# A two-layer decoder step on one core: LayerNorm between the layers by sums over partitions and token parts, weight and bias folded into the first one, layers written out

## The chip, the cores and the metric

One core of a Trainium2 chip runs the program. Its engines are TensorE (PE in the profile, its weight loads PEld), VectorE (DVE), ScalarE (ACT), GpSimd (POOL) and SyncE (SP, which here only issues transfers). Each works through its own queue in order; they wait for each other by semaphores. The metric is the device time of one execution in microseconds (us), and less is better.

## The reference, cut to what matters

1032 tokens (1024 of a prompt, 8 of a sample group) of width 1024 pass through a LayerNorm and two layers with the same structure. Each layer ends in a LayerNorm, so there are three of them:

```python
def layer_norm(x, g, b):
    mu = jnp.mean(xf, -1, keepdims=True)
    var = jnp.mean(jnp.square(xf - mu), -1, keepdims=True)
    return ((xf - mu) * lax.rsqrt(var + NORM_EPS) * g + b).astype(x.dtype)

hp = layer_norm(x_prompt, ln_in_g, ln_in_b)
for i in range(DEPTH):                     # trunk_layer:
    pv, pg, c_q, c_kv, k_r, ag, mg_pool, mg_attn = split_in(x @ w_in)
...
    sub = (sigmoid(mg_pool) * b_pool + sigmoid(mg_attn) * b_attn) @ w_out
    r = DN_ALPHA * x + sub + sigmoid(x @ ple_gate) * (p_i @ ple_proj)
    return layer_norm(r, ln_g, ln_b), ...
```

All arithmetic is to be that of 32-bit floats.

## The kernel before, in words

Activations lie feature by token: `MR`, `XH` and the like hold [128 partitions, 8 feature tiles, 1032 tokens]. Each 32-bit operand of a product is split into a high part (rounded to the matmul's format) and a low part (the rest), and a product is three matmuls: high by high, low by high, high by low. A *unit* (lines 550 to 564) is one tile of 128 output features for all tokens: for each of the input tiles it runs the three products over three thirds of 344 tokens, into three of PSUM's eight banks. Units alternate between banks 0 to 2 and 3 to 5. With eight input tiles a unit is 72 matmuls.

Weights are streamed. `SLABS` lists the slabs in the order of use; SP loads each in pieces of up to four tiles into a ring of four slots (lines 361 to 366), GpSimd splits a piece into `WH` and `WL` (lines 474 to 484), TensorE gives the slot back after its last use (`w_used`).

All engines run one loop over the two layers (`Fori(0, DEPTH)`), with smaller loops inside; waits in it are on values that hold the layer's number. A layer runs: the latent and gate units, four pairs of attention heads, the sample group's attention, the pooling mixer, the merging units, the gate and projection units, and last eight output units (`B_J`). After an output unit VectorE adds its banks to the feature tile of `MR` (line 1577).

The norm is computed token by row, by the helpers `stats` on VectorE (lines 1207 to 1236), `norm` on ScalarE (930 to 942) and `gain` on GpSimd (486 to 491), a tile of 128 tokens at a time, nine tiles. VectorE takes the statistics of a tile, ScalarE the root, VectorE its reciprocal and the shift, ScalarE normalises the row into `HT`, GpSimd multiplies by the weight, VectorE adds the bias. VectorE works on tile t's statistics, the scale of tile t - 1 and the bias of tile t - 3 in one step of its queue:

```python
own.need(stat)
v.bn_aggr(MV[0:n, p, :], STAT[0:n, p, :, :]...).then_inc(mv_done, 1)
...
if t >= 3:
    dve.wait_ge(ht_mul, TT * rnd + u + 1)
    v.tensor_tensor(HT[0:n, u, :], HT[0:n, u, :], BB[0:n, :], ALU.add).then_inc(ht_ready, 1)
```

For the first norm the input comes as rows. At a layer's beginning TensorE turns `HT` into features by 72 transpositions (lines 705 to 717), ScalarE copies the high part into `XH` (line 952), VectorE makes the low part `XL` (line 1254), and the first unit waits for all of it. At a layer's end TensorE turns `MR` into rows (lines 903 to 910), with three pairs of banks in turn: from tile 3 on a tile waits for the normalisation of the tile three before. The last norm's rows go to the output (line 459). SP loads weight and bias as broadcast rows for each norm (lines 375, 377, 454, 455) and the rope table after the last low part (lines 385, 386).

## Time and profile before

| | us |
|---|---|
| median of 3 runs | 2119.88 |
| lowest and highest | 2116.18, 2120.24 |
| the profiled execution | 2114.16 |
| its span, first to last instruction | 2112.3 |
| of it: until the first matmul of a unit | 60.18 |
| last matmul of layer 0 to first unit of layer 1 | 52.80 |
| after the last matmul of layer 1 | 39.50 |

The profile is of one execution, some microseconds below the runs without it. A busy TensorE is one that has matmuls in flight; the engines' shares are averages over stages with different limits, so the stretches are read one by one.

### The profile page before, as it was taken

To read this page: it belongs to the slowest core of one execution; us is meant where nothing else is said; L and a number is where in the kernel's file an instruction comes from. 1 tells how busy PE (TensorE), PEld (TensorE's weight loads), DVE (VectorE), ACT (ScalarE), POOL (GpSimd) and SP (SyncE) were. 2 spreads that over 40 slices of the span, in tenths; PEclk is the share of its full clock that TensorE was granted. 3 is DMA by queue.
4 is the path that set the end of the run, shared out by engine and by line. 5 is a ranking of instruction groups with operands and counts; after the bars stand their busy time and mean duration, and the time that the engine had idled before them with its cause. 6 is when DMAs were issued, how large, how long until landed. Compare 5 with 4: busy or idle time off the path is not lost.

```text
span 2112.3 us, 33982 instructions
## 1 busy us (share of the span) xinstructions
PE 1932.2 (91%) x12492; PEld 1836.6 (87%) x12492; DVE 895.1 (42%) x1502; ACT 518.2 (25%) x921; POOL 773.7 (37%) x769
## 2 busy tenths in 40 slices
PE   1998999999989999999869989999899899999995
PEld 1997888888789999999859978888878899999994
DVE  7234666663265112421263546666612821142206
ACT  3122444442121001110031334444412110020002
POOL 5332343342244333443253333344212533344434
PEclk9999999999989999999969999999999999999997
DMA  3114122045602221111101141022472132211121
GB/s 123 56 46 144 40 64 65 29 163 184 217 26 95 66 75 44 48 47 46 50 27 46 42 159 58 27 68 90 154 259 87 39 106 65 70 43 45 51 61 80
DMA packets 91239, 169.16 MB, mean 80 GB/s; under 512 B 11670, under 2 KB 36518, under 8 KB 90444
## 3 DMA queue, kind: packets, MB, share of 16 engines
q1 hardware_dynamic: 74528, 137.51, 21.0%
q10 hardware_dynamic: 16572, 29.89, 3.8%
q8 instruction: 76, 1.25, 0.2%
q14 instruction: 63, 0.52, 0.1%
HBM read 143.82 MB, written 24.00 MB: 79 GB/s over the span
## 4 chain that ended last, share of the span: by engine, by line
PE 70%; DVE 11%; issue 8%; ACT 7%; ACTq 1%; DMA 1%; POOL 1%; DVEq 0%; SPq 0%; POOLq 0%
PE PS L561 52%; PE PS L654 5%; PE PS L582 4%; DVE MX L1391 3%; ACT PB L1085 2%; ACT PTH L928 2%; PE PS L639 2%; PE PS L674 1%; DVE PS L1390 1%; PE PS L714 1%; PE PS L615 1%; PE PS L698 1%; DMA PLR<-in_ple 1%; DVE STAT L1217 1%; ACT FST L928 1%
## 5 line engine op out<-in xcount | busy, mean ns | idle before, releaser
L481 POOL CAST WH<-RAW 128x512 fp32r<-128x512 f32 (+3 forms) x296 | 194.6, 657 | 906.3 <-DMA RAW<-in_wstream 906.3
L483 POOL TENSOR_TENSOR WL<-RAW,WH 128x512 fp32r<-128x512 f32 (+3 forms) x296 | 377.6, 1276 | 23.8
L561 PE MATMUL PS<-XH,WH 128*128 128x344 f32 x1440 | 312.2, 325 | 14.5 <-DVEq L1499 11.0
L561 PE MATMUL PS<-XL,WH 128*128 128x344 f32 x1440 | 308.6, 323 | 0.0
L561 PE MATMUL PS<-XH,WL 128*128 128x344 f32 x1440 | 308.6, 323 | 0.0
L561 PEld LDWEIGHTS PS<-XH,WH 128*128 128x128 f32 x1440 | 245.3, 191 | 17.9 <-issue 12.9
L561 PEld LDWEIGHTS PS<-XH,WL 128*128 128x128 f32 x1440 | 244.8, 190 | 0.0
L561 PEld LDWEIGHTS PS<-XL,WH 128*128 128x128 f32 x1440 | 244.6, 190 | 0.0
L504 POOL TENSOR_SCALAR PB<-PB,RC 128x128 f32<-128x128 f32 (+7 forms) x128 | 95.8, 748 | 328.0 <-DVE RC L1373 328.0
L582 PE MATMUL PS<-XH,WH 128*128 128x344 f32 x384 | 127.4, 332 | 30.3 <-ACT FST L928 30.3
L1085 ACT ACTIVATE PB<-PS,NB 128x128 f32<-128x128 f32 (+7 forms) x128 | 94.9, 741 | 188.9 <-DVE NB L1392 188.0
L582 PE MATMUL PS<-XL,WH 128*128 128x344 f32 x384 | 124.2, 323 | 0.0
L582 PE MATMUL PS<-XH,WL 128*128 128x344 f32 x384 | 123.6, 322 | 0.0
L1547 DVE TENSOR_TENSOR SGP<-PS,SGP 128x1032 f32<-128x1032 f32 x16 | 19.7, 1233 | 234.4 <-PE PS L561 234.4
L582 PEld LDWEIGHTS PS<-XH,WH 128*128 128x128 f32 x384 | 72.5, 189 | 42.5 <-ACT FST L928 41.7
L1379 DVE TENSOR_TENSOR PTL<-PS,PTH 128x512 fp32r<-128x512 f32 (+3 forms) x128 | 75.7, 592 | 69.9 <-ACT PTH L928 68.9
L1391 DVE TENSOR_REDUCE MX<-PS 128x1 f32<-128x128 f32 (+7 forms) x128 | 97.0, 758 | 4.4
L491 POOL TENSOR_TENSOR HT<-HT,GB 128x1024 f32<-128x1024 f32 (+1 forms) x27 | 70.2, 2616 | 75.4 <-ACT HT L941 63.2
L928 ACT ACTIVATE PTH<-PS 128x512 fp32r<-128x512 f32 (+1 forms) x192 | 86.7, 487 | 32.7 <-PE PS L615 32.5
L1577 DVE TENSOR_TENSOR MR<-PS,MR 128x1032 f32 x16 | 19.7, 1233 | 155.0 <-PE PS L561 155.0
L604 PE MATMUL PS<-KH,QH 128*128 128x512 f32 (+1 forms) x192 | 75.0, 391 | 8.8 <-DVEq L1352 8.8
L561 PE MATMUL PS<-ML,WH 128*128 128x344 f32 x384 | 81.3, 320 | 0.0
(227 smaller groups left out, 3743.6 us busy)
## 6 DMA issues: line engine op xcount, KB each, us to landing
RAW<-in_wstream SPq DMA_DIRECT2D x232, 256.0 KB, 2.7
PAGES<-in_pages SPq DMA_DIRECT2D x128, 320.0 KB, 5.0
spill_g<-FST ACTq DMA_DIRECT2D x48, 172.0 KB, 1.9
SGL<-spill_g ACTq DMA_DIRECT2D x16, 516.0 KB, 4.6
spill_v<-VSTG ACTq DMA_DIRECT2D x16, 512.0 KB, 2.8
VSP<-spill_v SPq DMA_DIRECT2D x8, 1024.0 KB, 5.5
out_y_all<-HT SPq DMA_DIRECT2D x8, 512.0 KB
RAW<-in_wstream SPq DMA_DIRECT2D x24, 128.0 KB, 2.1
```

The costliest lines, as they stand in the source:

```text
L481: pool.tensor_copy(WH[:, slot, 0:size], RAW[:, slot, 0:size]).then_inc(w_high[slot], 1)
L483: pool.tensor_tensor(WL[:, slot, 0:size], RAW[:, slot, 0:size], f(WH[:, slot, 0:size]), ALU.subtract).then_inc(w_split[slot], 1)
L491: pool.tensor_tensor(HT[0:n, t, :], HT[0:n, t, :], GB[0:n, :], ALU.mult).then_inc(ht_mul, 1)
L504: pool.tensor_scalar(PB[:, n % 2, 0:keys], PB[:, n % 2, 0:keys], RC[:, n:n + 1], 1.0, ALU.mult, ALU.mult).then_inc(nm_done, 1)
L561: last = nc.tensor.matmul(PS[:, 3 * par + c, 0:CH], w[:, slot, at], x(k)[:, c * CH:(c + 1) * CH], start=(k == 0 and n == 0), stop=(k == kt ...
L582: last = nc.tensor.matmul(PS[:, FILL_BANK, 0:CH], w[:, slot, (k % 4) * P:(k % 4 + 1) * P], x[:, k, c * CH:(c + 1) * CH], start=(step == 0) ...
L604: last = nc.tensor.matmul(score_banks(n)[:, c:c + w], q[:, h, j * P:(j + 1) * P], k[:, h, c:c + w], start=(m == 0), stop=(m == 2))
L654: last = nc.tensor.matmul(PS[:, PV_BANKS[chunk % 2], 0:CH], w[:, slot, (k % 4) * P:(k % 4 + 1) * P], x[:, k, c * CH:(c + 1) * CH], start=( ...
L928: return nc.scalar.activation(dst, src, ACT.Copy)
L1085: nc.scalar.activation(PB[:, n % 2, 0:keys], score_banks(n)[:, 0:keys], ACT.Exp, bias=NB[:, n:n + 1], scale=SCALE, accum_out=SUM[:, n:n + ...
L1379: v.tensor_tensor(PTL[:, 0:w, c0:c0 + P], PS[:, 6, 0:w * P].rearrange("p (k c) -> p k c", c=P), f(PTH[:, 0:w, c0:c0 + P]), ALU.subtract).t ...
L1391: own(v.tensor_reduce(MX[:, n:n + 1], row[:, 0:(j + 1) * P], AX_X, ALU.max))
```

## The change

The two layers are written out in the program: the loop over layers becomes plain Python, so waits are on constants. The inner loops stay, except that over the output units. The first slab is loaded in two pieces of four tiles in place of four of two.

**First norm.** Weight and bias come as a small tile (`LNR`, 32 rows), which TensorE turns once into `LNC` (a column per feature tile). Rows are normalised without them, turned three tiles at a time into the eight banks (bank k holds feature tile k), and ScalarE applies scale and bias per partition on the way to `MR`, then copies the high part in halves of four feature tiles; VectorE makes the low parts. The tokens go in three parts: 384, 384 and 264 (`SPANS`).

**First two units of each layer** run in token thirds (`chunk`): both units for the first third, then the second, then the third, each third when its low parts are there.

**Norm between the layers.** No transposition: a shift (mean of feature tile 0's partitions) is subtracted from all of `MR`; squares (ScalarE) and their sums (VectorE) are gathered under the output units; the last two output units run in the three token parts, and sums over the partitions by a matrix of ones give mean and variance for a part, on all partitions at once. VectorE subtracts the mean, takes the reciprocal of the root over the whole part, and multiplies; ScalarE applies weight and bias.

**Last norm.** By rows as before, in `YT`; the last two output units run in token parts too, a part's three tiles are turned after the next part's products, into two pairs of banks; a normalisation is two activations of 512.

```diff
-SLABS = ([("c", KQ, KD, 4, 1)] + [("c", n, KD, 2, 1) for n in (*range(KQ + 1, KQ + KC + 1), *range(KQ))]
+SLABS = ([("c", n, KD, 2, 1) for n in (*range(KQ, KQ + KC + 1), *range(KQ))]
...
             x_load(0)
+            sp.dma_start(IDENT[:], ident).then_inc(ln_in, 16)
+            for a, src in enumerate((lng, lnb)):
+                sp.dma_start(LNR[2 * KD * a:2 * KD * (a + 1), :], ...).then_inc(ln_in, 16)
             x_load(1)
-            sp.dma_start(GB[:], lng[0:1, :].to_broadcast([P, D_MODEL])).then_inc(gb_in, 16)
...
-            with sp.Fori(0, DEPTH) as l:
+            for l in range(DEPTH):
                 slab(l, 0)
                 slab(l, 1)
-                sp.wait_ge(xl_done, TT * l + TT)
+                sp.wait_ge(xl_ready, 6 * l + 6)
                 sp.dma_start(TAB[:], table).then_inc(tab_in, 16)
...
+            def chunk(l, s0, xh, xl, c, cut, ready=None, done=None):
+                w, kt = cut[c].stop - cut[c].start, SLABS[s0][2]
+                for s in (s0, s0 + 1):
+                    par, tiles = par_of(s), piece_tiles(s)
...
+                        if ready is not None:
+                            pe.wait_ge(xl_ready, ready + 2 * c + j + 1)
+                        for k in range(tiles * j, tiles * (j + 1)):
+                            for n, (wt, x) in enumerate(((WH, xh), (WH, xl), (WL, xh))):
+                                last = nc.tensor.matmul(PS[:, 3 * par + c, 0:w], wt[:, slot, at], x(k)[:, cut[c]], ...)
+                        if c == 2:
+                            last.then_inc(w_used[slot], 1)
...
+            for t in range(TT):
+                n = tok(t)[1]
+                g, b = divmod(t, 3)
+                pe.wait_ge(hn_done, t + 1)
+                for k in range(KD):
+                    if g >= 1 and b == 0:
+                        pe.wait_ge(h_ready, KD * (g - 1) + k + 1)
+                    last = nc.tensor.transpose(PS[:, k, b * P:b * P + n], HT[0:n, t, k * P:(k + 1) * P], ...)
+            pe.wait_ge(h_ready, 3 * KD)
+            for l in range(DEPTH):
...
+                for c in range(3):
+                    chunk(l, 0, rows(XH), rows(XL), c, THIRDS, ready=6 * l)
+                for s in range(2, B_G):
...
+                def moments(c):
+                    pe.wait_ge(xc_ready, 6 * l + 2 * c + 2)
+                    pe.wait_ge(shift_ready, 3 * l + 3)
+                    pe.wait_ge(qa_done, 5 * l + 5)
...
+                    for n, x in enumerate((SA[:, SPANS[c]], MR[:, KD - 2, SPANS[c]], MR[:, KD - 1, SPANS[c]])):
+                        last = nc.tensor.matmul(PS[:, 6, 0:WIDTHS[c]], ONES[:], x, start=(n == 0), stop=(n == 2))
+                    last.then_inc(mean_done, 1)
+                    pe.wait_ge(lsq_ready, 6 * l + 2 * c + 2)
+                    for n, x in enumerate((QA[:, SPANS[c]], SQT[:, 0, SPANS[c]], SQT[:, 1, SPANS[c]])):
+                        last = nc.tensor.matmul(PS[:, 7, 0:WIDTHS[c]], ONES[:], x, start=(n == 0), stop=(n == 2))
+                    last.then_inc(var_done, 1)
+                def turned(c):
+                    pe.wait_ge(xc_ready, 6 * l + 2 * c + 2)
+                    for t in range(3 * c, 3 * c + 3):
+                        if t >= 2:
+                            pe.wait_ge(hn_done, TT + t - 1)
...
+                for m in range(KD - 2):
+                    unit(l, B_J + m, rows(MH), rows(ML), between=shift if l < LAST and m == 1 else None)
+                after = moments if l < LAST else turned
+                for c in range(3):
+                    chunk(l, B_J + KD - 2, rows(MH), rows(ML), c, SPANS, done=ck_done)
+                    if c >= 1:
+                        after(c - 1)
+                after(2)
...
+            def affine(r, c, src, ready):                            # ScalarE
+                for h in range(2):
+                    for k in range(4 * h, 4 * h + 4):
+                        ready(k)
+                        nc.scalar.activation(MR[:, k, SPANS[c]], src(k), ACT.Identity, bias=LNC[:, 1, r, k:k + 1],
+                                             scale=LNC[:, 0, r, k:k + 1]).then_inc(h_ready, 1)
+                    copy(XH[:, 4 * h:4 * h + 4, SPANS[c]], MR[:, 4 * h:4 * h + 4, SPANS[c]]).then_inc(hx_ready, 1)
...
+                last_squares(0)                                      # ScalarE, between the layers
+                for c in range(3):
+                    act.wait_ge(mean_done, 3 * l + c + 1)
+                    nc.scalar.activation(DV[:, SPANS[c]], PS[:, 6, 0:WIDTHS[c]], ACT.Identity, scale=1.0 / D_MODEL)...
+                    nc.scalar.activation(D2[:, SPANS[c]], PS[:, 6, 0:WIDTHS[c]], ACT.Square, scale=1.0 / D_MODEL)...
+                    act.wait_ge(vr_ready, 3 * l + c + 1)
+                    nc.scalar.activation(RV[:, SPANS[c]], RV[:, SPANS[c]], ACT.Sqrt, bias=EPSC[:]).then_inc(root_ready, 1)
+                    if c < 2:
+                        last_squares(c + 1)
+                    affine(l + 1, c, ...)
...
+                    if m == 1:                                       # VectorE, under the output units
+                        for n in range(KD):
+                            v.tensor_tensor(MR[:, n, :], MR[:, n, :], CB[:], ALU.subtract).then_inc(sb_done, 1)
...
+                last_tiles(0)                                        # VectorE, between the layers
+                for c in range(3):
+                    less_mean(c, 0)
+                    v.scalar_tensor_tensor(out=RV[:, SPANS[c]], in0=PS[:, 7, 0:WIDTHS[c]], ...).then_inc(vr_ready, 1)
+                    less_mean(c, 1)
+                    dve.wait_ge(root_ready, 3 * l + c + 1)
+                    scale = own.step(v.reciprocal(RV[:, SPANS[c]], RV[:, SPANS[c]]))
+                    if c < 2:
+                        last_tiles(c + 1)
+                    for h in range(2):
+                        v.tensor_tensor(row, row, RV[:, SPANS[c]]..., ALU.mult).then_inc(z_ready, 1)
+                    low_half(l + 1, c, 0)
+                    low_half(l + 1, c, 1)
```

`last_tiles(c)` adds a part's two accumulators to `MR`; `less_mean` subtracts the mean from half the feature tiles of a part; `low_half` makes half a part's low values; `last_squares` squares the last two feature tiles of a part. In the first norm VectorE calls `low_half` for part 0 after the statistics of tile 6, for part 1 after the step of tile 9, for part 2 after the last step; ScalarE calls `affine` for a part after normalising tiles 3, 6 and 8. In the last norm VectorE calls `last_tiles` before tiles 0, 3 and 6.

## Rows read from the trace of the kernel before

**Rows 1.** The page: its head, part 1 (busy time), part 2 (granted clock), part 4 (the chain).

```profile
span 2112.3 us, 33982 instructions
...
PE 1932.2 (91%) x12492; PEld 1836.6 (87%) x12492; DVE 895.1 (42%) x1502; ACT 518.2 (25%) x921; POOL 773.7 (37%) x769
...
PEclk9999999999989999999969999999999999999997
...
PE 70%; DVE 11%; issue 8%; ACT 7%; ACTq 1%; DMA 1%; POOL 1%; DVEq 0%; SPq 0%; POOLq 0%
```

**Rows 2.** Busy time by stretch; columns: stretch, us, each engine, clock, DMA, GB/s.

```profile
0.00:60.18 60.18, 12.42 (x73) 10.42 (x73) 45.14 (x68) 22.40 (x28) 29.97 (x23) 1.00 0.29 108
...
60.18:84.00 23.82, 23.82 (x141) 23.82 (x142) 0.00 (x0) 1.96 (x2) 9.26 (x10) 0.93 0.25 79
...
673.00:1042.00 369.00, 368.87 (x2340) 368.58 (x2338) 80.48 (x62) 32.02 (x31) 130.78 (x133) 1.00 0.19 57
...
1041.80:1094.60 52.80, 25.88 (x145) 20.76 (x144) 44.24 (x65) 20.89 (x27) 29.58 (x17) 0.68 0.01 4
...
2072.80:2112.30 39.50, 13.51 (x72) 10.46 (x72) 34.06 (x55) 12.58 (x18) 23.36 (x9) 0.62 0.27 107
```

**Rows 3.** Timeline of the start: start us, us, instruction [idle before <-releaser].

```profile
11.95 0.69 DVE L1216 BATCH_NORM_STATS2 STAT<-HT 128x6 f32<-128x512 f32 x1 [1.28 <-DMA HT<-in_x_all]
...
60.18 0.74 PE L561 MATMUL PS<-XH,WH 128*128 128x344 f32 x3 [1.34 <-DVE XL L1254]
...
64.99 3.18 SPq L365 DMA_DIRECT2D RAW<-in_wstream  x2
...
68.53 1.29 POOL L483 TENSOR_TENSOR WL<-RAW,WH 128x512 fp32r<-128x512 f32 x1
```

**Rows 4.** Groups of instructions, shapes apart: busy us, mean ns, idle before.

```profile
L1235 DVE TENSOR_TENSOR HT<-HT,BB 128x1024 f32<-128x1024 f32 x24 | 53.8, 2250 | 2.0 <-POOL HT L491 2.0
...
L941 ACT ACTIVATE HT<-PS,NM,RS 128x1024 f32<-128x1024 f32 x16 | 19.0, 1185 | 0.0
...
L928 ACT ACTIVATE QH<-QRAW 128x1032 fp32r<-128x1032 f32 x16 | 17.1, 1068 | 62.4 <-DVEq L1353 62.4
...
L928 ACT ACTIVATE PTH<-PS 128x384 fp32r<-128x384 f32 x32 | 15.7, 491 | 3.5 <-PE PS L615 3.3
...
L1357 DVE TENSOR_TENSOR QL<-QRAW,QH 128x1032 fp32r<-128x1032 f32 x8 | 9.9, 1235 | 7.0 <-ACT QH L928 7.0
...
L1295 DVE RECIPROCAL RT<-RT 128x1032 f32<-128x1032 f32 x4 | 26.4, 6598 | 0.3
```

**Rows 5.** Timeline of TensorE, two sums by ones between two units.

```profile
107.25 1.32 PE L725 MATMUL PS<-SQ,ONES 128*128 128x344 f32 x4
...
108.14 0.91 PE L561 MATMUL PS<-XH,WH 128*128 128x344 f32 x3
```

**Rows 6.** Timeline of the last normalisation.

```profile
2080.08 1.09 PE L908 MATMUL PS<-IDENT,MR 128*128 128x128 f32 x8 [2.93 <-ACT HT L941]
...
2085.78 0.69 DVE L1216 BATCH_NORM_STATS2 STAT<-PS 128x6 f32<-128x512 f32 x1
...
2087.67 1.19 ACT L941 ACTIVATE HT<-PS,NM,RS 128x1024 f32<-128x1024 f32 x1
...
2088.91 1.97 PE L908 MATMUL PS<-IDENT,MR 128*128 128x128 f32 x8 [2.60 <-ACT HT L941]
...
2089.07 0.68 DVE L1216 BATCH_NORM_STATS2 STAT<-PS 128x6 f32<-128x512 f32 x1
...
2098.94 0.68 DVE L1216 BATCH_NORM_STATS2 STAT<-PS 8x6 f32<-8x512 f32 x1
```

**Rows 7.** The page, part 3: an instruction queue; packets, MB, share.

```profile
q8 instruction: 76, 1.25, 0.2%
```

**Rows 8.** Timeline where layer 1 begins.

```profile
1068.62 1.57 PEld L714 LDWEIGHTS PS<-IDENT,HT 128*128 128x128 f32 x8 [2.73 <-issue]
...
1074.35 1.94 ACT L928 ACTIVATE XH<-PS 128x1024 fp32r<-128x1024 f32 x2 [1.45 <-issue]
```

More of the change, by code:

```diff
@@ L21 @@
 X_LOADS = ((0, 1), (1, 3), (3, 5), (5, TT))
+WIDTHS = (3 * P, 3 * P, T - 6 * P)
+SPANS = [slice(3 * P * c, 3 * P * c + w) for c, w in enumerate(WIDTHS)]
+THIRDS = [slice(c * CH, (c + 1) * CH) for c in range(3)]
+LAST = DEPTH - 1
 POOL_WINDOWS = (2, 4, 8, 16)
@@ L536, in _ @@
                         split(l, B_I + c, i, 8)
-                with pool.Fori(0, KD // 2) as i:
-                    for c in range(2):
-                        split(l, B_J + c, i, 2)
-                for t in range(TT):
-                    gain(l + 1, t)
+                for m in range(KD):
+                    split(l, B_J + m)
+            for t in range(TT):
+                gain(t)
         @block.tensor
@@ L546, in _, with unit @@
                 pe.sem_inc(w_used[slot], 1)
-            pe.wait_ge(const_in, 16 * 5)
+            pe.wait_ge(ln_in, 16 * 3)
             pe.wait_ge(ones_done, 2)
-            def unit(l, s, xh, xl, i=0, per=0):
+            def chunk(l, s0, xh, xl, c, cut, ready=None, done=None):
+                w, kt = cut[c].stop - cut[c].start, SLABS[s0][2]
+                for s in (s0, s0 + 1):
+                    par, tiles = par_of(s), piece_tiles(s)
+                    if c == 0:
+                        pe.wait_ge(unit_free[par], q_of(l, s) + 1)
+                    for j in range(SLABS[s][3]):
+                        slot, q = piece_of(l, s, j)
+                        if c == 0:
+                            pe.wait_ge(w_split[slot], q + 1)
+                        if ready is not None:
+                            pe.wait_ge(xl_ready, ready + 2 * c + j + 1)
+                        for k in range(tiles * j, tiles * (j + 1)):
+                            at = slice((k - tiles * j) * P, (k - tiles * j + 1) * P)
+                            for n, (wt, x) in enumerate(((WH, xh), (WH, xl), (WL, xh))):
+                                last = nc.tensor.matmul(PS[:, 3 * par + c, 0:w], wt[:, slot, at], x(k)[:, cut[c]],
+                                                        start=(k == 0 and n == 0), stop=(k == kt - 1 and n == 2))
+                        if c == 2:
+                            last.then_inc(w_used[slot], 1)
+                    if c < 2 and done is not None:
+                        last.then_inc(done, 1)
+            def unit(l, s, xh, xl, i=0, per=0, between=None):
                 par, kt, tiles = par_of(s), SLABS[s][2], piece_tiles(s)
@@ L564, in unit @@
                     last.then_inc(w_used[slot], 1)
+                    if between is not None:
+                        between(j)
             def rows(tensor, base=0):
@@ L1205, in _, with steps, stats @@
             v = nc.vector
-            def stats(rnd, src, wait):
-                own = Chain(dve, own_v["ln"], 2 * TT, rnd)
+            counted = [0]
+            def steps(per):
+                counted[0] += per
+                return Chain(dve, own_v, per, 0, counted[0] - per)
+            def stats(rnd, src, wait, bias=None, after=None):
+                own = steps(2 * TT)
                 for t in range(TT + 3):
@@ L1345, in _ @@
                     r = l * PAIRS + i
-                    own = Chain(dve, own_v["q"], 4, r)
+                    own = steps(4)
                     for h in range(2):
@@ new lines, in _, with last_tiles @@
+                own.end()
+                def last_tiles(c):
+                    if l < LAST:
+                        dve.wait_ge(sb_done, KD * l + KD)
+                    for n in range(2):
+                        if c < 2:
+                            dve.wait_ge(ck_done, 4 * l + 2 * c + n + 1)
+                        else:
+                            products(dve, l, B_J + KD - 2 + n)
+                        row = MR[:, KD - 2 + n, SPANS[c]]
+                        v.tensor_tensor(row, PS[:, 3 * n + c, 0:WIDTHS[c]], row, ALU.add).then_inc(xc_ready, 1)
+                    if c == 2:
+                        dve.wait_ge(xc_ready, 6 * l + 6)
+                        dve.sem_inc(unit_free[0], 1)
+                        dve.sem_inc(unit_free[1], 1)
@@ L1582, in _slabs @@
+                own.end()
 def _slabs(w):
```

291 lines of the change are left out of this document (191 added, 100 removed).

## The prediction, made before the changed kernel ran

> **What bounds the kernel now.** I read the page first: TensorE is busy 91% of the span, and 8% of the chain that ended last is "issue", waits that nothing in the profile explains [rows 1]. The granted clock is at its upper level (2.4 GHz) almost throughout and dips in the middle and at the end [rows 1]. The busy times by stretch then show where TensorE lacks work [rows 2]: the start (60.18 us, 12.4 us of TensorE), the change of layer (52.80 us from the last matmul of layer 0 to the first of layer 1), and the end (39.50 us after the last matmul). In between it is full: 2340 matmuls of 344 columns in 369 us, 0.158 us each. So only these three gaps, 152 us together, are to be had. In each, VectorE is the busiest engine (45.1, 44.2, 34.1 us), partly because the addition of the bias, x24 at 2.25 us, sits on it [rows 4].
>
> Profiled execution: 2114.16 us around a span of 2112.3; the timed runs have a median of 2119.88, 5.7 us more. I sum against the first and shift the result to the second.
>
> **Prices.** ScalarE: 1024 elements with a scale and a bias per partition out of PSUM take 1.185 us, a copy of 384 takes 0.491 and of 1032 from SBUF 1.068 [rows 4]. So an element costs 0.83 ns, the scaled form 0.33 us more than that and 0.37 from SBUF; neighbours overlap by 0.1. I take 0.55 us for 384 columns from PSUM, 0.59 from SBUF, 0.45 and 0.49 for 264, 1.45 for a copy of 4x384, 1.05 for 4x264. VectorE: 1032 elements take 1.235 us [rows 4], 1536 then 1.8 and 1056 1.3; its reciprocal costs 6.4 ns an element (6.598 us for 1032), so 2.45 us for 384 and 1.7 for 264 [rows 4]. A sum by ones over 344 columns is two records; four of them run from 107.25 to 108.14, 0.445 us a sum [rows 5], so 0.5 for 384 and 0.34 for 264.
>
> **A, the start.** Gone: the gain on GpSimd, the bias on VectorE, two broadcast loads. New: three small loads ahead of the second input load, one transposition of the constants, 24 scaled activations and six copies on ScalarE, six half-width subtractions on VectorE. Statistics of tile 3 begin when its load lands, 11.95 [rows 3]. A step of VectorE without the bias is some 1.75 us, and ScalarE normalises a tile 1.9 us into the step after its own (2085.78 to 2087.67 [rows 6]): tile 3 at 15.5 to 16.8, as the normalisation is now two activations, 1.4 us a tile in place of 1.2. ScalarE then works in program order: part 0 is 8 x 0.55 + 2 x 1.45 + two short waits = 7.5 us, ending at 24.3; tiles 4 and 5, 2.8 us; a wait to 30.0, because VectorE does two low halves (3.6 us) ahead of tile 7's statistics, behind which ScalarE stands; tile 6 to 31.5; part 1 to 39.0; tiles 7 and 8 to 42; the activations of part 2, with one copy between, 8 x 0.45 + 1.05 + 0.2, to 46.8. TensorE waits there for all 24 activations before its first unit, since their transposed tiles fill PSUM. First unit at 46.8 instead of 60.18 [rows 3]: **13.4 us gained**. Ends: if VectorE's waits vanish 42, if ScalarE's pieces run a quarter longer 52, so 8 to 18. The first two units, cut in token parts, keep their 24.4 us (144 matmuls, the slow first microseconds included [rows 2]). Their four weight pieces come free only in the third part: slot 0 at 65.6. From a free slot at 64.99 to its split at 69.82 takes 4.8 us [rows 3], so 70.4, ahead of the need at 71.2: no cost. SP's load of the table and everything queued behind it wait for the last low half, about 49, earlier than that slot.
>
> **B, the change of layer.** Let S be the end of the sixth output unit. Before: two units 22.7, gap 52.8, two units 24.4: 99.9 us. Gone: 144 transpositions, the token-wise statistics, gain and bias. After: three sums for the shift, 1.35 us between pieces of unit 1. VectorE then subtracts it from eight tiles, some 14 us against a unit of 11.4; it catches up by unit 3 (about 4 us a unit) and the accumulator banks are read first, so this is hidden; without that cover it would cost 14 us.
> Two token parts take 96 matmuls of 0.176, 16.8 us: call their end T. The third part follows the sums of part 0, three for the mean and three for the squares, and is over before T+10; it is the only TensorE work above the normalisation. The rest is a chain of VectorE and ScalarE. Part 0: mean copied at T+2.1, half the mean subtracted 1.8, variance 0.55, other half 1.8, reciprocal 2.45, additions of the next part 0.95, first product 1.8: T+11.6. ScalarE: four activations and a copy, 3.9 us, twice: T+15.5 and T+19.4; the low halves follow, T+17.3 and T+21.2. Part 1 stands behind them on both queues: first product T+30.5, ScalarE T+34.4 and T+38.3, last low half T+40.1. Part 2, 264 wide: product T+46.1, ScalarE T+49.2 and T+52.3, low halves T+50.5 and T+53.6. TensorE holds the next layer's first part behind the sums of part 2, which need additions that VectorE makes at T+28.7: start T+32.5, two parts to T+49.5, then the third waits for T+53.6 and three quarters of it, 5.7 us, for T+59.3. Sum: 1.35 + 16.8 + 59.3 = 77.5, **22.4 us gained**. Ends: a fifth either way on the 59.3, so 10 to 34. The table load of the square root falls in an idle stretch.
>
> **C, the end.** Before: 22.7 + 39.5 = 62.2 us from S. After: part 0 begins at T, 8.9 us earlier relative to S than its first transposition now, but only two PSUM slots turn where there were three. Now a step is 3.29 us (2085.78 to 2089.07 [rows 6]), bound by VectorE. With two slots the transpositions of a tile wait for the normalisation of the tile two before, which VectorE releases one step later: 1.85 us after a step's start, then ScalarE 1.4, then the transpositions. These take 1.09 us at 2080.08 with the clock at its upper level, 1.97 at 2088.91 [rows 6] where the stretch's mean is 0.62 [rows 2]. So a step is 4.45 us soon after matmuls and 5.3 later. Tiles 0 to 2 from T+1.2, the third part held back until T+7.1, tile 3 at T+14.15, tile 4 T+18.6, tile 5 T+23.9; VectorE finishes its step and adds part 2 (T+28.2), tile 6 at T+30.3, 7 at T+35.6, 8 at T+40.9; the tail as now, 2098.94 to 2112.3 [rows 6], 13.4 + 0.25. End: T+54.5 = S+71.3, **9.1 us lost**. Ends: at 3.3 us a step 1.6 lost, with slower halves 11. The clock decides part of this. The Trainium skill (TensorE: Matmul & The Clock Gate, Why this matters for your kernels) says that pauses between bursts put the clock at half: it speaks against this part of the change, and its sum is the 9.1; with the clock up throughout it would be 5.7.
>
> **D, layers written out.** Register arithmetic in front of waits and the jump back go. At the layer's start TensorE shows 2.73 and ScalarE 1.45 us of issue [rows 8], but inside the gap B replaces. Elsewhere no row shows the registers; bounds: nothing excludes a loss of 4 us, and a sixteenth of the chain's issue (8% of 2112 [rows 1]) is 10. I take **3 gained**, nearer zero, since TensorE is full there.
>
> Sum: -13.4 - 22.4 + 9.1 - 3 = -29.7; 2114.16 becomes 2084.5, on the median **2090**.
>
> **Rivals.**
> 1. The end keeps its pace: the two slots hide behind VectorE's 3.3 us. -37.2, 2083. Against it: the two slots' chain is longer by its own rows. 0.12.
> 2. The parts do not overlap: the next layer's first part starts only after the last low half, T+53.6 + 24.5 = T+78.1, B gains 3.6. That is also the case in which the change does not do what its title says, a normalisation under the units. For it: only the 5.8 us third part covers anything, and VectorE's queue is in order. Against: the waits count by part. -10.9, 2109. 0.13.
> 3. Jumps and registers cost more than rows show, D is 10: -36.7, 2083. The issue share speaks for it, the full TensorE against. 0.10. The Trainium skill (Runtime: NRT & Kernel Launch, Instruction fetch mechanics) says that a taken branch breaks prefetch; no run here shows what the outer jump costs alone.
> 4. Slower: straight code starves an engine. 76 instruction packets on one queue [rows 7]; if each made TensorE wait, it decides from 0.4 us a packet (29.7 / 76), and 0.5 us gives 2128. The wait of 1.45 us at a jump [rows 8] would be enough. Against: 33982 executed instructions [rows 1] do not grow, and the full stretch has no such pause [rows 2]. 0.04.
>
> No change at all 0.03; forecast 0.58.
>
> **Numbers.** Own range, errors of A 5, B 8, C 5 and D 7 together 13: 2077 to 2103; with rival 2 and the low ones 2074 to 2108. A measurement tells 0.2%, 4 us, from no change. Faster: forecast, rivals 1 to 3, 0.93 less a margin: 0.92; same 0.03; slower 0.05.
>
> **What would show it.** First unit near 47; at the change of layer a gap of some 23 us between T+10 and T+32, reciprocals of 2.4 us; in layer 1 the third part of units 0 and 1 waiting for VectorE; at the end steps of 4.4 to 5.3 us between statistics with transpositions released by ScalarE. Wrong if the first unit starts after 55, the second layer's third unit comes later than 90 us after S, or the last steps stay near 3.3.

## The result, and the profile after

The changed kernel takes 2100.28 us (median of 6 runs, 2094.56 to 2104.23), the kernel before beside it 2117.09: ratio 0.9916, 95% interval 0.9902 to 0.993, or 16.8 us faster. The forecast was a gain of 29.7 us, 12.9 more than measured; 2100.28 lies inside its own range (2077 to 2103), near the upper end. The profiled execution took 2100.76 us around a span of 2099.0, so the two spans shown differ by 13.3 us.

The page of the changed kernel, its head and parts 1, 2 and 4, against [rows 1]:

```profile
span 2099.0 us, 31419 instructions
...
PE 1934.7 (92%) x12391; PEld 1834.4 (87%) x12391; DVE 896.2 (43%) x1478; ACT 549.7 (26%) x987; POOL 725.3 (35%) x743
...
PEclk7999999998989999999989999999999999999996
...
PE 69%; DVE 13%; ACT 10%; issue 3%; DMA 2%; ACTq 1%; POOL 1%; DVEq 0%; SPq 0%; POOLq 0%
```

The share of "issue" fell from 8% to 3%, some 100 us of the chain, while the span fell by 13: most of what was booked as issue is now booked as an engine's work. One subtraction of VectorE shows it (`MXL`, 128x1032): the chain of before books it at 616.58 as 0.07 us of VectorE and 1.08 of issue, that of the changed kernel run again books it at 600.95 as 1.54 us of VectorE. That share was no store of time.

Busy time by stretch (us, PE, PEld, DVE, ACT, POOL, clock, DMA share, GB/s), against [rows 2]:

```profile
0.00:48.54 48.54, 18.58 (x74) 13.37 (x74) 22.65 (x51) 35.80 (x58) 7.80 (x14) 0.74 0.34 123
48.54:74.00 25.46, 25.46 (x145) 25.46 (x146) 1.99 (x6) 3.02 (x3) 1.91 (x2) 0.88 0.17 47
1014.10:1031.20 17.10, 17.02 (x98) 16.70 (x97) 6.07 (x6) 2.12 (x3) 3.40 (x2) 1.00 0.06 17
1031.20:1063.60 32.40, 17.40 (x81) 12.94 (x80) 26.30 (x18) 15.16 (x24) 11.83 (x8) 0.76 0.12 33
1063.60:1091.60 28.00, 24.94 (x149) 23.75 (x149) 13.10 (x12) 16.05 (x24) 2.04 (x3) 0.98 0.15 47
2044.10:2099.00 54.90, 21.03 (x122) 17.91 (x120) 28.49 (x58) 14.66 (x27) 21.85 (x9) 0.63 0.19 77
```

The start ends at 48.54 instead of 60.18 and ScalarE (35.80 us) has taken VectorE's place as its busiest engine. At the change of layer TensorE now works in all three stretches; of the 18.1 us that it still idles there, 15.0 are in the middle one. The end is 54.90 us from the end of the second token part's products, at a clock of 0.63.

To see where the time goes between these places, I took the start of TensorE's first product with a given tile as a landmark, and the differences between landmarks, for eight executions (two of each kernel unchanged, four of the experiments below). "Start" runs from 0 to layer 0's first sum of squares; "change" from the first output unit of layer 0 to layer 1's first sum of squares; "end" from layer 1's first output unit to the end of the span. "Middle" is everything between, in a layer (layer 0 / layer 1), and the four columns before it are pieces of it: from the absorbed queries to the first sample scores; from the end of the sample group's values to the first mixer product; the mixer, to the first merging unit; from there to the first product with `PMH`.

| execution | start | queries | to mixer | mixer | to PMH | middle | change | end |
|---|---|---|---|---|---|---|---|---|
| before | 107.25 | 10.70 / 9.18 | 23.60 / 21.97 | 38.95 / 39.71 | 20.14 / 19.67 | 843.63 / 840.13 | 190.79 | 130.50 |
| before again | 107.83 | 10.73 / 9.15 | 21.92 / 21.97 | 41.60 / 38.70 | 19.24 / 20.08 | 844.45 / 839.01 | 190.68 | 130.53 |
| e1, layers out | 108.44 | 9.17 / 9.19 | 21.98 / 21.93 | 41.82 / 41.49 | 20.76 / 18.97 | 843.74 / 840.66 | 190.84 | 130.62 |
| e2, ring moved | 109.92 | 9.19 / 13.47 | 21.95 / 23.61 | 41.48 / 42.40 | 19.24 / 19.09 | 838.13 / 849.00 | 189.96 | 130.59 |
| after | 96.69 | 13.45 / 10.73 | 23.61 / 21.92 | 42.51 / 41.51 | 19.24 / 21.46 | 847.34 / 844.79 | 170.38 | 139.80 |
| after again | 96.23 | 9.18 / 10.71 | 21.96 / 23.61 | 41.56 / 42.28 | 18.98 / 21.70 | 841.33 / 847.39 | 170.35 | 138.90 |
| e3, three slots | 94.99 | 10.72 / 10.71 | 23.61 / 23.61 | 42.42 / 38.57 | 20.10 / 21.63 | 846.37 / 844.38 | 170.35 | 133.11 |
| e4, old end | 95.59 | 9.16 / 9.16 | 21.98 / 21.98 | 42.37 / 42.40 | 19.94 / 20.94 | 843.31 / 844.34 | 170.32 | 130.84 |

Change and end repeat within a microsecond for one program text. The middle does not: it moves by several microseconds from one execution to the next, in steps (9.2, 10.7 or 13.5 for the queries; 22.0 or 23.6 to the mixer, once 20.4, in e7). By means over the upper four rows and the lower four, the start gave 12.5 us, the change of layer 20.2, the end (after and after again) took 8.8, and the middles took 5.1 (2.1 in layer 0, 3.0 in layer 1): 18.8 us in all, beside 16.8 by the medians.

### The profile page after: what moved, and what is told of

Same layout as the page of the kernel before. It is cut to its first block, busy times and chain, and to the rows that moved or that the text cites. A ratio compares the mean times of both kernels' runs of the same rounds, so it can differ in the third digit from the quotient of the medians.

```text
span 2099.0 us, 31419 instructions
## 1 busy us (share of the span) xinstructions
PE 1934.7 (92%) x12391; PEld 1834.4 (87%) x12391; DVE 896.2 (43%) x1478; ACT 549.7 (26%) x987; POOL 725.3 (35%) x743
## 3 DMA queue, kind: packets, MB, share of 16 engines
q1 hardware_dynamic: 73440, 135.43, 20.8%
## 4 chain that ended last, share of the span: by engine, by line
PE 69%; DVE 13%; ACT 10%; issue 3%; DMA 2%; ACTq 1%; POOL 1%; DVEq 0%; SPq 0%; POOLq 0%
PE PS L603 49%; PE PS L698 5%; PE PS L626 4%; DVE MX L1537 3%; PE PS L585 3%; ACT PB L1181 2%; ACT PTH L1009 2%; DVE PTL L1525 2%; PE PS L683 2%; ACT MR L1035 1%; PE PS L718 1%; PE PS L659 1%; DMA PLR<-in_ple 1%; DVE PS L1536 1%; PE PS L742 1%
## 5 line engine op out<-in xcount | busy, mean ns | idle before, releaser
L603 PE MATMUL PS<-XH,WH 128*128 128x344 f32 x1344 | 291.1, 325 | 16.6 <-DVEq L1645 15.6
L603 PE MATMUL PS<-XL,WH 128*128 128x344 f32 x1344 | 288.1, 323 | 0.0
L603 PE MATMUL PS<-XH,WL 128*128 128x344 f32 x1344 | 287.3, 322 | 0.0
L603 PEld LDWEIGHTS PS<-XH,WH 128*128 128x128 f32 x1344 | 228.6, 191 | 20.2 <-DVEq L1645 16.7
L603 PEld LDWEIGHTS PS<-XH,WL 128*128 128x128 f32 x1344 | 228.2, 190 | 0.0
L603 PEld LDWEIGHTS PS<-XL,WH 128*128 128x128 f32 x1344 | 228.1, 190 | 0.0
L626 PE MATMUL PS<-XH,WH 128*128 128x344 f32 x384 | 127.9, 333 | 28.9 <-ACT FST L1009 28.9
L626 PE MATMUL PS<-XL,WH 128*128 128x344 f32 x384 | 124.8, 325 | 0.0
L626 PE MATMUL PS<-XH,WL 128*128 128x344 f32 x384 | 124.0, 323 | 0.0
L626 PEld LDWEIGHTS PS<-XH,WH 128*128 128x128 f32 x384 | 73.0, 190 | 40.9 <-ACT FST L1009 40.2
L683 PE MATMUL PS<-PTH,VSP 128*128 128x256 f32 x320 | 75.9, 273 | 3.6 <-DVE PTL L1529 3.5
L1709 DVE TENSOR_TENSOR SGA<-PS,SGA 128x1032 f32<-128x1032 f32 x16 | 19.7, 1231 | 135.0 <-PE PS L603 135.0
L683 PE MATMUL PS<-PTL,VSP 128*128 128x256 f32 x320 | 74.3, 279 | 0.0
```

Source lines behind the costliest of these rows:

```text
L603: last = nc.tensor.matmul(PS[:, 3 * par + c, 0:CH], w[:, slot, at], x(k)[:, c * CH:(c + 1) * CH], start=(k == 0 and n == 0), stop=(k == kt ...
L626: last = nc.tensor.matmul(PS[:, FILL_BANK, 0:CH], w[:, slot, (k % 4) * P:(k % 4 + 1) * P], x[:, k, c * CH:(c + 1) * CH], start=(step == 0) ...
L683: last = nc.tensor.matmul(PS[:, o_bank(g), lo:2 * P], VSP[:, kb, h * P:(h + 1) * P], pt[:, kb, lo:2 * P], start=(kb == 0 and m == 0), stop ...
```

## The experiments

My theory after seeing the result: A, B and C came out about as worked out, and the miss lies in the middles, which the change hardly touches. I expected that writing out the layers gains there by itself, and that the changed kernel loses this gain again by small shifts of time. Against it stood that the written-out layers cost time (rival 1 of e1) or are worth nothing (its rival 2), that the moved ring makes the loss (e2), and, later, that chance does (e10, e11).

**Layers written out alone (e1), and with the ring moved (e2).** In e2 a piece's slot also counts from the whole stream, as in the changed kernel.

```diff
-            with pe.Fori(0, DEPTH) as l:        # and on the four other engines
+            for l in range(DEPTH):
--- e2 besides
-SLABS = ([("c", KQ, KD, 4, 1)] + [("c", n, KD, 2, 1) for n in (*range(KQ + 1, KQ + KC + 1), *range(KQ))]
+SLABS = ([("c", n, KD, 2, 1) for n in (*range(KQ, KQ + KC + 1), *range(KQ))]
```

> The kernel before with nothing but its loop over the two layers written out. Theory (the straight code itself gains, and the changed kernel loses the gain in stages that the change does not touch, by small shifts of time): 3 to 8 us faster than before, and the stretch from the first layer's third unit to its sixth output unit 3 to 4 us shorter in each layer. Rival 1 (straight code costs, by the fetching of instructions or by waits): 3 to 8 us slower, with the mixer's stretch longer than before's 27.65 us. Rival 2 (registers and jumps cost nothing): within 2 us of before.

> The kernel before with its layers written out, and the first slab in two pieces of four tiles in place of four of two, so that every later piece lies two slots on in the ring, as in the changed kernel. If the place in the ring makes the loss in the middle of the layers: 5 us or more slower than with the layers written out alone, and the mixer's stretch near 30 us. If it does not: within 2 us of the layers written out alone.

e1: ratio 1.0009 (0.9985 to 1.0033); e2: 1.0006 (0.9988 to 1.0023). Writing out the layers gains nothing that can be measured: executed instructions fall from 33982 to 31828 and the chain's issue from 8% to 5%, and the time stays. The interval of e1 runs from 3 us faster to 7 us slower, so my theory's gain of 3 to 8 us is out but for its lower edge, and its middles (843.74 and 840.66) are not 3 to 4 us shorter either; a loss of some microseconds is not excluded. The ring's place makes no difference that these two runs show.

One column of the table speaks for a loss. With the loop (before, before again) the mixer took 39.7 us on the mean of four layers, at most 41.60; with the layers written out (the other six rows) it took 41.5 to 42.5 in 11 of 12 layers and 38.57 in one. That would be some 2 us a layer. Two executions of the loop are few, so this is a sign and not shown, and its reason stays open.

**Both kernels once more, unchanged (e10, e11).**

> The kernel before, unchanged, for another execution. If the stages in the middle of a layer take one of several times by chance: the stretch from the absorbed queries to the first sample scores (10.70 and 9.18 us), from the sample scores' end to the first mixer product (23.60 and 21.97) or from there to the first merging unit (38.95 and 39.71) differs in this execution by over 1 us, while the start (107.25 us to the sums of squares) and the change of layer (190.79 us from the first output unit to those sums) stay within 1.5 and 0.5 us. If the program sets them: all stay within 0.5 us.

> The changed kernel, unchanged, for another execution. If chance sets the stages in the middle: the stretch from the absorbed queries to the first sample scores (13.45 and 10.73 us) takes another of 9.2, 10.7 and 13.5 in at least one layer, the mixer's (42.51 and 41.51) moves by over 1 us in at least one, and the change of layer stays within 0.5 us of 170.38. If the changed program sets them: all within 0.5 us.

In each of the two, pieces of the middle moved as the theory of chance asks (before, 2114.29 us: 23.60 to 21.92 and 38.95 to 41.60; after, 2095.98 us: 13.45 to 9.18 in layer 0 and 21.92 to 23.61 in layer 1), while change and start held. Only the mixer of the changed kernel moved by less than the 1 us that I had asked for (0.95 and 0.77). Two mechanisms are seen in the timelines.

First, VectorE and GpSimd. Where a subtraction with two inputs from SBUF on either engine overlaps one on the other, the later one stretches. The timeline (start us, us, instruction [idle before <- what ended it]) of before at the mixer's second low half, then that of after, then after again:

```profile
616.58 1.23 DVE L1504 TENSOR_TENSOR MXL<-MXF,MXH 128x1032 fp32r<-128x1032 f32 x1 [0.15 <-DVE SPGB L1498]
616.65 3.45 POOL L530 TENSOR_TENSOR OGL<-OT,OGH 128x1032 fp32r<-128x1032 f32 x1
```

```profile
606.67 2.41 POOL L550 TENSOR_TENSOR OGL<-OT,OGH 128x1032 fp32r<-128x1032 f32 x1
...
606.72 3.45 DVE L1650 TENSOR_TENSOR MXL<-MXF,MXH 128x1032 fp32r<-128x1032 f32 x1
```

```profile
600.95 1.54 DVE L1650 TENSOR_TENSOR MXL<-MXF,MXH 128x1032 fp32r<-128x1032 f32 x1
...
601.36 3.42 POOL L550 TENSOR_TENSOR OGL<-OT,OGH 128x1032 fp32r<-128x1032 f32 x1
```

VectorE was ahead by 0.07 us in before and behind by 0.05 in after, and that cost it 2.2 us on the path. The mixer as a whole gains less when this pair comes out the other way: in after again VectorE's next subtraction (`PML`) and the sum behind it (`SUMA`) took 1.60 and 2.27 us, where after had 1.23 each, and its mixer is 0.95 us shorter. The Trainium skill (SBUF — State Buffer, Who interferes with whom) says that issue order decides which of the two engines blocks; these three pairs agree.

Second, TensorE's clock. Before the absorbed queries TensorE waits 1.8 us; the timeline of after, then of after again:

```profile
479.77 0.36 PE L683 MATMUL PS<-PTH,VSP 128*128 128x256 f32 x1 [1.77 <-DVE PTL L1529]
...
482.22 6.99 PE L858 MATMUL PS<-QSF,UKT 64*128 64x8 f32 x32
```

```profile
480.90 0.36 PE L683 MATMUL PS<-PTH,VSP 128*128 128x256 f32 x1 [1.78 <-DVE PTL L1529]
...
482.90 3.74 PE L858 MATMUL PS<-QSF,UKT 64*128 64x8 f32 x32
```

The same wait and the same 32 products, 6.99 or 3.74 us: the granted clock in after was 0.50 (1.2 GHz) from 482.29 to 489.21. In after again it fell too, but only behind these products: the next ones take 0.49 us each from 487.02 to 489.88, and 0.32 from 490.41. The steps on the way to the mixer are of this kind as well: in after TensorE is busy throughout that stretch in both layers, 23.61 us at a mean clock of 0.71 and 21.92 at 0.77. In the twelve executions without e8's edit the queries took 9.2 us in 13 of 24 layers, 10.7 in 9 and 13.5 in 2.

**The clock kept up (e8; e12 with the edits of e9).**

```diff
                     pe.wait_ge(fill_free, 6 * r + 6)
+                    if i == PAIRS - 1:
+                        for n in range(12):
+                            nc.tensor.transpose(PS[:, FILL_BANK, 0:P], IDENT[:], IDENT[:])
```

> The changed kernel with 12 transpositions of the identity into a free bank in the wait of TensorE (1.77 us) ahead of the last product of the prompt's attention. They add nothing to the result. If that wait is what makes the clock fall, and the place at which it falls makes the stretch from the absorbed queries to the first sample scores 13.45 us in layer 0 and 10.73 in layer 1 of the changed kernel in place of 9.17: both stretches at 9.2 or less, up to 6 us gained in the profiled execution. If the clock falls for another reason (the small products of 8 columns themselves): the stretch still takes one of 9.2, 10.7, 13.5, and the time is as of the changed kernel within 3 us.

> The third pair of banks, the later halves, and the 12 transpositions in TensorE's wait before the absorbed queries. If those keep the clock up: the stretch from the absorbed queries to the first sample scores 9.2 us or less in both layers again, and 0 to 3 us under the run with two edits. If the two stretches of 9.15 were chance: one of them at 10.7 or 13.5, and the time within 3 us of the run with two edits.

e8: 2095.2 us, ratio 0.9904 (0.9881 to 0.9926), the two stretches 9.15 and 9.16. But e12: 10.71 and 10.70 with the wait filled, and 0.9839 (0.9816 to 0.9862), as e9. TensorE in layer 0 of e12:

```profile
480.41 1.47 PE L850 MATMUL PS<-IDENT 128*128 128x128 f32 x12
482.20 0.36 PE L683 MATMUL PS<-PTH,VSP 128*128 128x256 f32 x1 [0.31 <-issue]
...
484.19 4.27 PE L861 MATMUL PS<-QSF,UKT 64*128 64x8 f32 x32
...
488.85 0.49 PE L698 MATMUL PS<-XL,WH 128*128 128x344 f32 x1
```

Of the wait 0.31 us is left, and the clock falls all the same (0.49 us a product at 488.85). So filling the wait does not keep the clock up. e8's two values prove nothing, as 13 of 24 layers have them without the edit, and its time is that of the changed kernel within the intervals. What does decide stays open.

**The end: a third pair of banks (e3), and the old end (e4).**

```diff
-            return (6, 8, 1) if t % 2 == 0 else (0, 4, 3)
+            return (0, 4, 3) if t in (1, 4, 7) else (1, 5, 3) if t in (3, 6) else (6, 8, 1)
...
-                        if t >= 2:
-                            pe.wait_ge(hn_done, TT + t - 1)
+                        if t == 2:
+                            pe.wait_ge(hn_done, TT + 1)
+                        if t >= 4:
+                            pe.wait_ge(hn_done, TT + t - 2)
--- e4 instead: in the last layer units 6 and 7 whole, nine tiles turned behind them as before the change
+                        pe.wait_ge(hn_done, TT + t - 2)          # t >= 3
+                        nc.tensor.transpose(PS[0:n, 2 * ((t + 1) % 3) + k // 4, ...], MR[:, k, c0:c0 + n], IDENT[:])
```

> The changed kernel with a third pair of PSUM banks (1 and 4, free once part 1 has been added) in the turn of the last norm from its fourth tile on. If the two slots make the loss at the end (forecast: steps of 4.45 to 5.3 us in place of 3.29): steps of 3.3 to 3.6 us from tile 4 on, the end 5 to 8 us earlier than in the changed kernel, ratio to the kernel before near 0.989. If VectorE or the clock makes it: under 2 us, ratio 0.991 to 0.992.

> The changed kernel with the end of the last layer undone: its last two output units whole, then the transpositions of the kernel before with three pairs of banks. If the end is the loss that the forecast made it, 9.1 us: ratio to the kernel before 0.987 to 0.988, and 39 to 40 us from the last matmul to the end as before. If the token parts pay there: slower than the changed kernel, ratio over 0.993.

e3: 2089.92 us, 0.9874 (0.9849 to 0.9899); e4: 2090.97, 0.9882 (0.9864 to 0.9901). Both beat the changed kernel. The end falls from 139.80 to 133.11 and 130.84 us: e4 returns 9.0 us, e3 6.7. From the last product of a unit to the end e4 takes 39.8 us, as before. So by these executions the old end is still 2.2 us shorter than the third pair of banks, and the token parts did not pay at the end. Transpositions of the last norm, after (T is 2044.15):

```profile
2058.18 1.03 PE L980 MATMUL PS<-IDENT,MR 128*128 128x128 f32 x8
...
2062.51 1.97 PE L980 MATMUL PS<-IDENT,MR 128*128 128x128 f32 x8 [3.29 <-ACT YT L1024]
...
2067.76 1.97 PE L980 MATMUL PS<-IDENT,MR 128*128 128x128 f32 x8 [3.29 <-ACT YT L1024]
...
2073.26 1.97 PE L980 MATMUL PS<-IDENT,MR 128*128 128x128 f32 x8 [3.52 <-DVE MR L1763]
...
2078.52 1.97 PE L980 MATMUL PS<-IDENT,MR 128*128 128x128 f32 x8 [3.29 <-ACT YT L1024]
...
2083.78 1.87 PE L980 MATMUL PS<-IDENT,MR 128*8 128x128 f32 x8 [3.29 <-ACT YT L1024]
```

and in e3 (T is 2041.04):

```profile
2059.39 1.09 PE L982 MATMUL PS<-IDENT,MR 128*128 128x128 f32 x8 [2.42 <-ACT YT L1026]
...
2066.93 3.68 PE L982 MATMUL PS<-IDENT,MR 128*128 128x128 f32 x16 [6.44 <-DVE MR L1765]
...
2072.19 1.87 PE L982 MATMUL PS<-IDENT,MR 128*8 128x128 f32 x8 [1.59 <-ACT YT L1026]
```

VectorE in e3:

```profile
2057.67 1.22 DVE L1783 TENSOR_TENSOR YT<-YT,BB 128x1024 f32<-128x1024 f32 x1
...
2060.33 2.58 DVE L1783 TENSOR_TENSOR YT<-YT,BB 128x1024 f32<-128x1024 f32 x1
```

The six lines of after are tiles 3 to 8. With two pairs a tile from tile 5 on is turned 5.25 to 5.5 us after the last, on the release of ScalarE (`YT`) except for tile 6, the first of part 2; with three, two tiles go at once (6 and 7 at 2066.93) and the last is turned at T+31.2 in place of T+39.6. What then holds part 2 back is VectorE's addition (6.44 us before 2066.93), so the steps average 3.9 us (statistics of tile 3 at 2056.14, of tile 8 at 2075.63), not the 3.3 to 3.6 I expected. VectorE comes to it late: its addition of the bias, 1.22 us alone, takes 2.58 where GpSimd's multiplication of 2.35 us has begun before it (at 2059.48).

**The middle: the third input later (e5), `OGL` last (e6), with three slots (e7).**

```diff
--- e5: ScalarE; on VectorE PLL likewise, ahead of the last pair of merging units
-                act.wait_ge(ple_in, 16 * l + 16)
-                copy(PLH[:], PLR[:]).then_inc(plh_done, 1)
...
                 with act.Fori(0, KD // 2 - 1) as i:
                     gates(i)
+                act.wait_ge(ple_in, 16 * l + 16)
+                copy(PLH[:], PLR[:]).then_inc(plh_done, 1)
                 gates(KD // 2 - 1)
--- e6: GpSimd
-                    m = s - slab_of("pg", 2)
-                    if 0 <= m < PAIRS:
+                    for m in range(PAIRS) if s == B_M - 1 else ():
```

> The changed kernel with the high and low halves of the third input of the layer (PLH on ScalarE, PLL on VectorE) made ahead of the last pair of merging units in place of ahead of the first, so that ScalarE's first gate no longer stands behind the load of PLR (7.36 us in layer 0, 9.81 in layer 1 of the changed kernel). If that load is on the path in the middle of both layers: the stretch from the first merging unit to the first product with PMH (19.24 and 21.46 us) falls to 12 to 14, 14 to 18 us in all, ratio to the kernel before 0.983 to 0.985. If TensorE then only waits for the next thing (VectorE's last low half, the weights): under 4 us, ratio over 0.990.

> The changed kernel with GpSimd's four subtractions OGL moved from between the mixer's weight splits to behind the last of them. If VectorE and GpSimd hold each other up there (VectorE's 128x1032 subtraction took 3.45 us in place of 1.23 beside one of them): the stretch from the first mixer product to the first merging unit (42.51 and 41.51 us) falls to 37 to 40, ratio to the kernel before 0.988 to 0.990. If the splits alone do it, or VectorE is held up by something else: that stretch stays at 41 or more, ratio as of the changed kernel, 0.9916.

> The changed kernel with three edits at once: the third pair of banks at the end, the halves PLH and PLL later, the subtractions OGL last. If the places are apart and each gain is its own: 8.7 us at the end, 14 to 18 at the load, about 5 at the mixer, 28 to 32 us under the changed kernel, ratio to the kernel before 0.977 to 0.980. If what is gained in the mixer is only a longer wait at the load or the reverse: 18 to 24 us, ratio 0.981 to 0.984.

e5: 2088.18 us, 0.9873 (0.9851 to 0.9895). The stretch to `PMH` fell to 17.37 and 17.06 us, not to 12 to 14, and the ratio fits neither of my two cases. By stretch, after and then e5:

```profile
646.07:665.31 19.24, 18.28 (x110) 18.00 (x109) 7.35 (x5) 5.13 (x5) 10.80 (x8) 0.94 0.43 152
1657.49:1678.95 21.46, 17.81 (x110) 17.52 (x109) 7.42 (x5) 4.86 (x4) 10.20 (x7) 0.97 0.50 170
```

```profile
640.15:657.52 17.37, 17.37 (x109) 17.37 (x109) 4.43 (x4) 2.14 (x2) 8.54 (x7) 0.98 0.49 168
1650.98:1668.04 17.06, 17.06 (x111) 17.06 (x110) 5.52 (x4) 2.87 (x3) 7.51 (x9) 1.00 0.48 171
```

TensorE is busy from end to end now: the two units in the stretch are 108 products of 0.158 us, 17.1 us, which I had overlooked. The load could cost no more than 1.9 and 4.4 us there. In layer 1 of after it had taken 9.81 us, and TensorE, after a wait of 3.65 us, started again at half its clock (0.287 us a product until 1682.3), which cost another 1.7 (177.88 us from `PMH` to `PLH`, 176.22 in e5). The three together are 8 us, beside some 9 by the ratios (0.9916 less 0.9873, of 2117).

e6: 0.993 (0.9912 to 0.9948), e7: 2092.81 us, 0.9892 (0.9868 to 0.9917). The mixer grew to 43.9 us in both layers of both, and e7 lies some 5 us under the changed kernel (0.9916 less 0.9892, of 2117), not 28 to 32. The collision moved, as the timeline of e6 shows:

```profile
615.45 12.49 POOL L549 TENSOR_TENSOR OGL<-OT,OGH 128x1032 fp32r<-128x1032 f32 x4
```

```profile
605.41 1.24 DVE L1624 TENSOR_TENSOR SUMB<-SUMA 128x1037 f32<-128x1037 f32 x1
...
618.89 3.46 DVE L1624 TENSOR_TENSOR SUMA<-PVX 128x1039 f32<-128x1039 f32 x1
622.38 3.34 DVE L1624 TENSOR_TENSOR SUMB<-SUMA 128x1037 f32<-128x1037 f32 x1
625.76 3.29 DVE L1624 TENSOR_TENSOR SUMA<-SUMB 128x1033 f32<-128x1033 f32 x1
```

The line of POOL is GpSimd's four subtractions in a row. The others are VectorE's sums: one at 605.41 with GpSimd idle, 1.24 us, and three for the last window. These three lost 6.4 us; the mixer grew by only 1.4 to 2.4, as VectorE was held up less in the windows before (a correction of 8 columns of `MXF` took 0.17 us in place of after's 2.28).

**The better version (e9): third pair of banks and the third input later.**

> The changed kernel with the third pair of banks at the end and the halves PLH and PLL later, the subtractions OGL where they were. If the two gains add up, as they lie in different stages: 8.7 us at the end and some 6 us in front of the products with PMH (2.2 in layer 0, 4.4 in layer 1), 13 to 17 us under the changed kernel, ratio to the kernel before 0.983 to 0.986. If the gain of the later halves was mostly the chance of the executions looked at: 8 to 10 us, ratio 0.987 to 0.988.

2084.88 us (2079.87 to 2087.52), ratio 0.9845 (0.982 to 0.9869): it beats both kernels, the changed one by some 15 us (0.9916 less 0.9845, of 2117). The gains add up, stage by stage too: 17.35 and 17.59 us to `PMH`, 133.08 at the end. The old end of e4 with the later halves was not run; by the ends in the table I estimate some 2 us less still.

## Why the prediction held, and which step failed

The time fell inside the range, but 12.9 us of the forecast gain did not come, nearly the whole 13 that I had allowed to either side, and the errors of A, B and D point the same way. The mechanisms of A, B and C are as forecast; D is not.

**A, the start.** Forecast 13.4, measured to the first sum of squares 12.5 on the mean and 10.6 in the profiled execution. The steps, ScalarE and TensorE in after:

```profile
16.92 2.33 ACT L1035 ACTIVATE MR<-PS,LNC 128x384 f32<-128x384 f32 x4
...
32.03 2.33 ACT L1035 ACTIVATE MR<-PS,LNC 128x384 f32<-128x384 f32 x4
...
43.56 1.96 ACT L1035 ACTIVATE MR<-PS,LNC 128x264 f32<-128x264 f32 x4 [0.91 <-PE PS L757]
...
48.54 0.65 PE L585 MATMUL PS<-XH,WH 128*128 128x344 f32 x1 [4.33 <-ACT MR L1035]
```

Parts 0 and 1 begin at 16.92 and 32.03 (forecast 16.8 and 31.5). Part 2 begins at 43.56, not 42, mostly because ScalarE waits there 0.91 us for transpositions that TensorE makes at the lower clock (granted 0.50 from 41.29 to 44.40). The first two units then take 25.4 us, not 24.4: they run at half the clock until 54.4 (0.287 us a product). The weights cost nothing, as worked out. My 0.83 ns an element does not follow from the two copies beside it, whose difference (one from PSUM, one from SBUF) gives 0.89; it did no harm, as part 0 took ScalarE 7.5 us, as forecast.

**B, the change of layer.** Forecast 22.4, measured 20.2. T is 1031.2, where the sums of part 0 begin. VectorE and TensorE in after:

```profile
1031.12 0.81 PE L962 MATMUL PS<-SA,ONES 128*128 128x384 f32 x2
1031.76 1.45 PE L962 MATMUL PS<-MR,ONES 128*128 128x384 f32 x4
1033.05 0.81 PE L968 MATMUL PS<-QA,ONES 128*128 128x384 f32 x2
...
1040.92 4.19 DVE L1811 TENSOR_TENSOR MR<-MR,RV 128x1536 f32<-128x1536 f32 x2
...
1060.13 1.25 PE L962 MATMUL PS<-SA,ONES 128*128 128x264 f32 x2 [14.94 <-DVE MR L1763]
...
1060.33 3.43 DVE L1811 TENSOR_TENSOR MR<-MR,RV 128x1536 f32<-128x1536 f32 x2 [0.25 <-DVE MR L1763]
...
1076.28 2.43 DVE L1811 TENSOR_TENSOR MR<-MR,RV 128x1056 f32<-128x1056 f32 x2
...
1083.94 1.26 DVE L1382 TENSOR_TENSOR XL<-MR,XH 128x1056 fp32r<-128x1056 f32 x1 [1.85 <-ACT XH L1009]
...
1091.60 0.72 PE L603 MATMUL PS<-XH,WH 128*128 128x344 f32 x3 [0.39 <-POOL WL L505]
```

The first product of part 1 ends at T+30.9 (forecast 30.5), the last low half at T+54.0 (53.6), the second unit at T+60.4 (59.3); TensorE's gap above the normalisation is the 14.94 us before 1060.13 (T+14 to T+29), not some 23 from T+10 to T+32: I had counted as idle the sums of part 1 in front of it and those of part 2 behind it. The shift sums took 1.9 us rather than 1.35, because I had read the price of a sum too low: the three sums for the mean of part 0 run from 1031.12 to 1033.05, 0.64 us each for 384 columns and not 0.5. The four records of [rows 5] start 0.29 us apart, so a sum of 344 columns is 0.58 us; I had counted only up to the next product, whose record begins while the last sum's still runs. And part 0's products and low halves took VectorE 2.0 us longer than part 1's (4.19 us against 3.43 for the two products, 2.64 and 2.17 against 1.76 for each low half), while GpSimd split weights; I had no term for that. The order of events was right in each line, and most terms a little short. The third unit also waits 0.39 us for weights, whose load stands on SP behind the wait for the last low half. Rival 2 (parts that do not overlap) is out: the next layer's first part starts at 1065.02, T+33.8, 20 us ahead of the last low half's end.

**C, the end.** Forecast 9.1 lost, measured 8.4 to 9.3; tiles 3 to 8 were turned at T+14.0, 18.4, 23.6, 29.1, 34.4 and 39.6 (forecast 14.15, 18.6, 23.9, 30.3, 35.6, 40.9), and T to the end is 54.85 (54.5). Rival 1 is out. The Trainium skill (TensorE: Matmul & The Clock Gate, Why this matters for your kernels) spoke against this part by its rule on pauses; the trace agrees: 1.97 us for eight transpositions from tile 4 on, against 1.03 at tile 3. The lower clock by itself does not make the loss: e4 turns its tiles at 1.97 us as well, from its fifth on, and its end is as short as before's. Most of it is the two pairs of banks', as e3 gets 6.7 us back with a third.

**D, the layers written out: the step that failed.** "I take 3 gained, nearer zero" rested on no row that shows a gain, only on bounds from the chain's issue. e1 came out 2 us slower (0.0009 of 2117), with an interval from 3 us faster to 7 slower. And for what the rest of the change does to the stages that it leaves alone the forecast had no term at all, which is a term of zero without a reason: the middles took 5.1 us by the means. D's 3 us and these 5.1 are 8 of the 12.9 us missed; B's 2.2 and A's 0.9, less 0.3 that C came out better, leave 2 open. How much of the 5.1 belongs to the change is not settled. The two upper rows with the layers written out (e1, e2) have middles 2.2 us longer in all than the two with the loop, so part of it may be D's own, at the mixer. Some of it is seen (layer 1 in three of the changed kernel's four: 21 us and more to `PMH`, where the upper four rows never passed 20.8), the rest is steps that either program can take: in e8, the changed kernel with 12 transpositions more, the middles took 837.37 and 847.67, no more together than in the upper rows (1685.0, beside 1683.5 to 1687.1). Rival 3 (jumps cost 10 us) is out. The Trainium skill (Runtime: NRT & Kernel Launch, Instruction fetch mechanics) says that a branch breaks prefetch; e1 shows that the one jump back per engine costs nothing measurable here. Rival 4 (straight code starves an engine) is out as well, by the upper end of e1's interval; the queue with 76 instruction packets has 79 in after.

## What to carry to other kernels

A term that no row of the trace carries should stand at zero in the sum, with its bounds in the range only; "issue" in a chain is not time to be had until an experiment has taken it away. Give the stages that a change leaves alone a bound too, as it shifts the engines against each other there. Time a stage in two executions before you explain a difference of a few microseconds in it: stages that repeat within 0.2 us (the change of layer) carry a theory, stages that jump do not. And when a transfer on the path is moved off it, first add up the work that fills the stretch anyway.

## What the runs showed of the hardware that I had not expected

A difference of 0.1 us in who comes first between VectorE and GpSimd decides which of the two is held up: VectorE's subtraction of 1.23 us or GpSimd's of 2.41, either of which then takes 3.45. TensorE's granted clock can fall at different products of one and the same sequence, so that 9.2, 10.7 or 13.5 us go by in the same stretch. Between two executions of one program the middle of a layer differs by 6 us (layer 0 of the changed kernel: 847.34 and 841.33), and the clock makes most of it: 4.3 us in the queries and 1.65 on the way to the mixer, beside 0.95 in the mixer and 0.9 the other way in the remaining pieces.
